# Eight head pairs as a deeper pipeline in the two attention mixers of a streaming encoder

## The edit

The order of the work in the mixers is changed; the SwiGLU blocks are as before. There are two tiles of scores in PSUM, used in turn, and the output product of the mixer is summed in other banks (`Y_MIX`). Three filler blocks now lie between the scores of a pair and its transposes, and none behind them: after the transposes of pair pp come the product with v of pair pp - 1 and the scores of pair pp + 1. The first scores come after six blocks, not seven. The blocks of v are moved to other places, the weights come in another order and to other slots, and an output half can be done in two steps (`kks`). In the last group both halves of row 0 do their first step, then both their second. ScalarE and VectorE follow the new order; in the stick-breaking mixer ScalarE makes the next pair's weights ahead of copying out the transposes.

```diff
@@ -67,31 +67,52 @@
 NORM_SCALE = [(2 * ALPHA, 4 * EPS), (ALPHA, EPS), (2 * ALPHA, 4 * EPS)] * DEPTH
 
 
+MIX_ORDER = ([("v", 0), ("v", 1), ("q", 0), ("k", 0), ("q", 1), ("k", 1), ("q", 2), ("k", 2), ("v", 2),
+              ("q", 3), ("k", 3), ("v", 3)] + [("o", g) for g in range(GROUPS)])
+
+FIRST_BLOCKS = [("v", 0, 0), ("v", 1, 0), ("v", 0, 1), ("v", 1, 1), ("q", 0, 0), ("k", 0, 0)]
+DURING = [[("q", 0, 1), ("k", 0, 1), ("q", 1, 0)],
+          [("k", 1, 0), ("q", 1, 1), ("k", 1, 1)],
+          [("q", 2, 0), ("k", 2, 0), ("q", 2, 1)],
+          [("k", 2, 1), ("v", 2, 0), ("v", 2, 1)],
+          [("q", 3, 0), ("k", 3, 0), ("q", 3, 1)],
+          [("k", 3, 1), ("v", 3, 0), ("o", 0, 0, 0)],
+          [("v", 3, 1), ("o", 1, 0, 0), ("o", 0, 0, 1), ("o", 1, 0, 1)],
+          [("o", 0, 1, 0), ("o", 1, 1, 0), ("o", 0, 1, 1), ("o", 1, 1, 1), ("o", 2, 0, 0)]]
+LAST_TURNED = [("o", 2, 0, 1)]
+LAST_OUT = [("o", 3, 0, 0), ("o", 3, 0, 1), ("o", 2, 1, 0), ("o", 2, 1, 1), ("o", 3, 1, 0)]
+BLOCKS = FIRST_BLOCKS + [todo for during in DURING for todo in during if todo[0] != "o"]
+OUTS = [todo for during in DURING for todo in during if todo[0] == "o"] + LAST_TURNED + LAST_OUT + [("o", 3, 1, 1)]
+
+
...
-MIX_SLOTS = [0, 1, 4, 2, 3] + [4, 0, 1, 2, 3] * 2 + [4]
+MIX_SLOTS = [0, 1, 4, 2, 3, 0, 4, 1, 2, 3, 4, 0, 1, 2, 3, 4]
 SLOT = (FFN_SLOTS + MIX_SLOTS + FFN_SLOTS) * DEPTH
 assert len(SLOT) == UNITS and len(FFN_SLOTS) == UNITS_FFN and len(MIX_SLOTS) == UNITS_MIX
 
 
+def uses_done(n):
+
+    for at in MIX_UNIT:
+        if at <= n < at + UNITS_MIX:
+            return at + RELEASED.index(MIX_ORDER[n - at]) + 1
+    return n + 1
+
+
...
-
-MIX_ORDER = ([("v", 0), ("v", 1), ("q", 0), ("k", 0), ("q", 1), ("k", 1)]
-             + [(what, g) for g in range(2, GROUPS) for what in "vqk"] + [("o", g) for g in range(GROUPS)])
-
-BLOCKS = [("v", 0, 0), ("v", 1, 0), ("v", 0, 1), ("v", 1, 1)]
-for group in range(GROUPS):
-    if group >= 2:
-        BLOCKS += [("v", group, 0), ("v", group, 1)]
-    BLOCKS += [(what, group, pair) for pair in range(2) for what in "qk"]
-FIRST_BLOCKS = 7
-
-
-
-AHEAD = [(6, 7), (8, 9), (10, 11), (12, 13), (14, None), (15, 16), (None, 17), (None, None)]
+AHEAD = [(5, 6), (7, 8), (9, None), (10, 11), (12, 13), (14, 15), (16, None), (17, None)]
 
 KEYS = 384
 SPANS = [(256, 384), (0, 256)]
...
@@ -162,13 +183,14 @@
         TILE = [psum[:, 2:4, :], psum[:, 0:2, :]]
         TURN = psum[:, 4, :]
         Y = [[psum[:, 5, :], psum[:, 6, :]], [psum[:, 7, :], psum[:, 3, :]]]
+        Y_MIX = [[psum[:, 7, :], psum[:, 2, :]], [psum[:, 3, :], psum[:, 1, :]]]
 
         def XT(piece):
 
             a, b = PIECES[piece]
             return psum[:, 4 + piece, 0:(b - a) * P]
 
-        SCORES = psum[:, 0:2, 0:KEYS]
+        SCORES = [psum[:, 0:2, 0:KEYS], psum[:, 5:7, 0:KEYS]]
         HEADOUT = psum[:, 4, 0:SEQ]
 
...
@@ -240,17 +262,7 @@
             if b == 0:
                 eng.wait_ge(proj_done, m * 3 * GROUPS + sum(x[2] == 0 for x in BLOCKS[:i + 1]))
             else:
-                eng.wait_ge(unit_used, MIX_UNIT[m] + MIX_ORDER.index((what, g)) + 1)
-
-        def fillers(pp):
-
-
-            o = [("o", g, r, half) for g in range(GROUPS) for r in range(ROWS) for half in range(2)]
-            if pp < PAIRS - 2:
-                at = FIRST_BLOCKS + 3 * pp
-                return (BLOCKS[at:at + 3] + o)[:3], 2
-            at = 4 * (pp - (PAIRS - 2)) + 1
-            return o[at:at + 4], 3
+                eng.wait_ge(unit_used, uses_done(MIX_UNIT[m] + MIX_ORDER.index((what, g))))
 
 
...
-            def half_block(r, half, d, n, count, ready=None):
+            def half_block(r, half, d, n, count, ready=None, y=Y, kks=(0, 1)):
 
                 s = SLOT[n]
                 rows, cols = slice(r * P, (r + 1) * P), slice(half * HALF, (half + 1) * HALF)
-                for kk in range(2):
+                for kk in kks:
                     k = 2 * d + kk
                     if ready:
                         ready(kk)
-                    last = three(Y[r][half], (hT_hi[:, k, rows], hT_lo[:, k, rows]),
+                    last = three(y[r][half], (hT_hi[:, k, rows], hT_lo[:, k, rows]),
                                  (as_rows(w_hi[s])[:, kk, cols], as_rows(w_lo[s])[:, kk, cols]),
                                  k == 0, k == 2 * count - 1)
                 return last
...
                 last.then_inc(proj_done if b == 0 else unit_used, 1)
 
-            def out_half(m, g, r, half):
+            def out_half(m, g, r, half, kks=(0, 1)):
 
                 n = MIX_UNIT[m] + 3 * GROUPS + g
-                if half == 0:
+                if (r, half) == (0, 0):
                     unit_ready(n)
+                if (g, r) == (0, 0) and half == 1:
+
+                    pe.wait_ge(proj_copied, (m + 1) * len(BLOCKS) - 1)
+                if (g, r, half) == (0, 1, 0):
+
+                    pe.wait_ge(proj_copied, (m + 1) * len(BLOCKS))
                 if (g, r, half) == (0, 1, 1):
 
-                    pe.wait_ge(proj_copied, (m + 1) * len(BLOCKS))
+                    pe.wait_ge(probsT_done, (m + 1) * PAIRS - 1)
 
                 last = half_block(r, half, g, n, GROUPS,
-                                  lambda kk: pe.wait_ge(headout_lo, m * PAIRS + 2 * g + kk + 1))
+                                  lambda kk: pe.wait_ge(headout_lo, m * PAIRS + 2 * g + kk + 1), Y_MIX, kks)
+                if kks == (0,):
+                    return
                 if (r, half) == (1, 1):
                     last.then_inc(unit_used, 1)
                 elif g == GROUPS - 1:
@@ -540,14 +560,14 @@
                 g, p = pp // 2, pp % 2
 
                 pe.wait_ge(proj_copied, m * len(BLOCKS) + BLOCKS.index(("k", g, p)) + 1)
-                if m * PAIRS + pp > 0:
-                    pe.wait_ge(probsT_done, m * PAIRS + pp)
+                if pp >= 2:
+                    pe.wait_ge(probsT_done, m * PAIRS + pp - 1)
                 q, k = qT[g % 2], kT[g % 2]
                 for r, (a, b) in enumerate(SPANS):
                     for h in range(2):
                         part = slice(h * HD, (h + 1) * HD)
-                        last = pe.matmul(SCORES[:, h, a:b], q[part, p, r * P:(r + 1) * P], k[part, p, 0:b - a],
-                                         start=True, stop=True)
+                        last = pe.matmul(SCORES[pp % 2][:, h, a:b], q[part, p, r * P:(r + 1) * P],
+                                         k[part, p, 0:b - a], start=True, stop=True)
                 last.then_inc(scores_done, 1)
 
...
@@ -577,28 +597,29 @@
                 proj_block(m, 1, t, TURN_BETWEEN_MIX)
                 transpose_x(t, 1, (2,))
                 proj_block(m, 2, t)
-                for i in range(3, FIRST_BLOCKS):
+                for i in range(3, len(FIRST_BLOCKS)):
                     proj_block(m, i)
+                scores(m, 0)
                 for pp in range(PAIRS):
-                    scores(m, pp)
-                    todo, turn = fillers(pp)
-                    for j, block in enumerate(todo):
-                        if j == turn:
-                            turn_probs(m, pp)
-                        if block[0] == "o":
-                            out_half(m, *block[1:])
+                    for todo in DURING[pp]:
+                        if todo[0] == "o":
+                            out_half(m, *todo[1:])
                         else:
-                            proj_block(m, BLOCKS.index(block))
-                    head_out(m, pp)
-                last_g = GROUPS - 1
-                out_half(m, last_g - 1, 0, 1)
+                            proj_block(m, BLOCKS.index(todo))
+                    turn_probs(m, pp)
+                    if pp > 0:
+                        head_out(m, pp - 1)
+                    if pp + 1 < PAIRS:
+                        scores(m, pp + 1)
+                for todo in LAST_TURNED:
+                    out_half(m, *todo[1:])
+                head_out(m, PAIRS - 1)
                 for half in range(2):
-                    out_half(m, last_g, 0, half)
-                for half in range(2):
-                    out_half(m, last_g - 1, 1, half)
-                out_half(m, last_g, 1, 0)
+                    out_half(m, GROUPS - 1, 0, half, kks=(0,))
+                for todo in LAST_OUT:
+                    out_half(m, *todo[1:], kks=(1,) if todo[1:3] == (GROUPS - 1, 0) else (0, 1))
                 finish((0, 1))
-                out_half(m, last_g, 1, 1)
+                out_half(m, GROUPS - 1, 1, 1)
                 finish((2,))
 
...
             def hi_unit(n):
                 if n < UNITS:
-                    hi_part(n, n % RAW, n // RAW + 1, SLOT[n], former(n))
+                    before = former(n)
+                    hi_part(n, n % RAW, n // RAW + 1, SLOT[n], None if before is None else uses_done(before))
 
...
             def copy_proj(m, i):
                 what, g, b = BLOCKS[i]
                 wait_block(act, m, i)
-                if g >= 2:
```

(86 more changed lines are left out.)

## The computation

```python
def reference(x, ...):
    for i in range(DEPTH):                       # 2 layers
        h = swiglu(x, ffn_w_gate[i, 0], ffn_w_up[i, 0], ffn_w_down[i, 0])
        x = layer_norm(ALPHA * x + 0.5 * h, ln_g[i, 0], ln_b[i, 0])
        if i % N_MIXERS == 0:
            y = chunked_rel_attention(x, w_qkv_a[j], w_o_a[j], rel_bias)
        else:
            y = stick_breaking_attention(x, w_qkv_b[j], w_o_b[j])
        x = layer_norm(ALPHA * x + y, ln_g[i, 1], ln_b[i, 1])
        h = swiglu(x, ffn_w_gate[i, 1], ffn_w_up[i, 1], ffn_w_down[i, 1])
        x = layer_norm(ALPHA * x + 0.5 * h, ln_g[i, 2], ln_b[i, 2])
...
    # the stick-breaking weights of one block of 128 queries
        z = jnp.einsum('bqhd,bkhd->bhqk', q_b, k_b) * scale
        log_beta = jnp.where(causal, jax.nn.log_sigmoid(z), -jnp.inf)
        log_1m_beta = jnp.where(causal, jax.nn.log_sigmoid(-z), 0.0)
        stick = lax.cumsum(log_1m_beta, axis=-1, reverse=True) - log_1m_beta
        a = jnp.exp(log_beta + stick)
        outs.append(jnp.einsum('bhqk,bkhd->bqhd', a, v_b))
```

## Baseline

| | |
|---|---|
| median of three executions | 997.62 us (997.26 to 997.72) |
| the profiled execution | 997.23 us, span 995.5 us |
| TensorE busy | 980.5 us, 98% of the span |
| TensorE weight loads, beside the products | 842.8 us, 85% |
| VectorE busy | 630.3 us, 63% |
| ScalarE busy | 491.6 us, 49% |
| GpSimd busy | 44.6 us, 4% |
| mean granted TensorE clock | 0.998 of full speed |

### Its profile

One profiled execution on the slowest core, in us unless ns is written; L12 is line 12 of the kernel. 1 busy time (PEld: TensorE's weight loads), 2 busy tenths in 40 slices (PEclk: granted clock), 3 DMA queues, 4 the chain that ended last, 5 costly groups with the idle time before them and its releaser, 6 DMA issues.

```text
span 995.5 us, 14574 instructions
## 1 busy us (share of the span) xinstructions
PE 980.5 (98%) x5638; PEld 842.8 (85%) x5638; DVE 630.3 (63%) x744; ACT 491.6 (49%) x627; POOL 44.6 (4%) x72
## 2 busy tenths in 40 slices
PE   9999999999999999999999999999999999999996
PEld 7888888899987888888888888889888688888885
DVE  5566674766557666674675666657576586666734
ACT  5555562357653455563255555534565435545530
POOL 1100000000001000000000000001121110000000
PEclk9999999999999999999999999999999999999999
DMA  9865556466632665557565655654554435655621
GB/s 318 272 190 179 200 189 239 164 186 223 203 122 89 210 200 178 196 184 253 169 197 161 191 185 196 254 178 155 179 196 140 127 122 176 196 181 185 224 97 43
DMA packets 136958, 182.90 MB, mean 184 GB/s; under 512 B 5936, under 2 KB 120784, under 8 KB 136912
## 3 DMA queue, kind: packets, MB, share of 16 engines
q1 hardware_dynamic: 134032, 173.56, 53.3%
q0 software_dynamic: 2592, 8.17, 2.6%
q10 hardware_dynamic: 288, 0.52, 0.2%
HBM read 181.16 MB, written 1.07 MB: 183 GB/s over the span
## 4 chain that ended last, share of the span: by engine, by line
PE 91%; DVE 5%; POOL 1%; issue 1%; ACT 1%; DMA 0%; POOLq 0%; SPq 0%; DVEq 0%
PE psum L423 30%; PE psum L425 15%; PE psum L368 14%; PE psum L369 13%; PE psum L370 13%; DVE stick L988 2%; PE psum L549 1%; PE psum L559 1%; POOL stick L1105 1%; PE psum L570 1%; PE psum L356 1%; DVE probs L995 1%; DVE stats L889 1%; DVE x L909 1%; DVE x L886 1%
## 5 line engine op out<-in xcount | busy, mean ns | idle before, releaser
L831 DVE TENSOR_TENSOR w_lo<-raw,w_hi 128x2048 fp32r<-128x2048 f32 x162 | 369.2, 2290 | 204.4 <-ACT w_hi L638 204.1
L423 PE MATMUL psum<-xT,w_hi 128*128 128x512 f32 x1280 | 452.9, 399 | 0.0
L425 PE MATMUL psum<-xT,w_lo 128*128 128x256 f32 x1280 | 359.5, 281 | 0.0
L638 ACT ACTIVATE w_hi<-raw 128x2048 fp32r<-128x2048 f32 x162 | 307.5, 1909 | 96.0 <-PE psum L370 83.0
L423 PEld LDWEIGHTS psum<-xT,w_hi 128*128 128x128 f32 x1280 | 240.5, 188 | 59.8
L425 PEld LDWEIGHTS psum<-xT,w_lo 128*128 128x128 f32 x1280 | 241.8, 189 | 0.2
L368 PE MATMUL psum<-w_hi,hT_hi 128*128 128x512 f32 x416 | 164.0, 394 | 0.0
L370 PE MATMUL psum<-w_hi,hT_lo 128*128 128x512 f32 x416 | 162.1, 390 | 0.0
L369 PE MATMUL psum<-w_lo,hT_hi 128*128 128x512 f32 x416 | 162.0, 389 | 0.0
L681 ACT ACTIVATE hT_hi<-hiddenT 128x256 f32 (+1 forms) x80 | 33.4, 418 | 198.3 <-DVE hiddenT L860 198.3
L368 PEld LDWEIGHTS psum<-w_hi,hT_hi 128*128 128x128 f32 x416 | 78.1, 188 | 17.4 <-issue 1.7
(11 more groups left out here) (81 smaller groups left out, 745.4 us busy)
## 6 DMA issues: line engine op xcount, KB each, us to landing
raw<-in_ffn_w_down SPq DMA_DIRECT2D x88, 512.0 KB, 4.3
raw<-in_ffn_w_gate SPq DMA_DIRECT2D x86, 512.0 KB, 4.0
raw<-in_ffn_w_up SPq DMA_DIRECT2D x86, 512.0 KB, 4.9
raw<-in_w_qkv_a SPq DMA_DIRECT2D x24, 512.0 KB, 4.7
raw<-in_w_qkv_b SPq DMA_DIRECT2D x24, 512.0 KB, 4.6
raw<-in_w_o_a SPq DMA_DIRECT2D x8, 512.0 KB, 4.3
raw<-in_w_o_b SPq DMA_DIRECT2D x8, 512.0 KB, 4.0
gain<-in_ln_g POOLq DMA_DIRECT2D x6, 512.0 KB, 3.8
```

Source lines behind the costliest of these rows:

```text
L423: pe.matmul(acc, as_gu(w_hi[s])[:, k, at:at + P], xT[:, kk, :, :], start=kk == 0, stop=False)
L425: last = pe.matmul(acc[:, 0:SEQ], as_gu(w_lo[s])[:, k, at:at + P], xT[:, kk, 0, :], start=False, stop=kk == KD - 1)
L638: act.activation(w_hi[slot][:], raw[raw_slot][:], ACT.Copy).then_inc(hi_done, 1)
L831: dve.tensor_tensor(w_lo[slot][:], raw[raw_slot][:], w_hi[slot][:], ALU.subtract).then_inc(lo_done, 1)
```

## Measured

The edit hardly moved the run time (-0.32%).

The changed kernel takes 994.44 us (median of 7 executions, 994.03 to 994.72) against 997.62 us: ratio 0.9968, 95% interval 0.9956 to 0.998, 3.2 us less. The profiled execution's span falls from 995.5 to 992.3 us.

What follows compares the result with a forecast made beforehand. The prediction took TensorE to bound both mixers, idle only in the second, waiting for stick weights. Its terms, -5.7 + 1.1 + 1.4 - 1.4 = -4.6 us, gave 993.2 us, between 991.0 and 996.0.

Steps and rivals of the forecast that it cites:

- four terms of the sum: Both mixers: waits for stick weights -5.7 us, first scores +1.1, mixer ends +1.4, fewer changes between kinds of product -1.4.
- The price: Second mixer's waits for stick weights: 4.1 us from 74.11 against 70.04 us, plus the first pair's 1.6 us, 5.7 us.
- missing cover: Second mixer: two filler blocks do not cover the stick chain; a third adds over 2 us and should end every wait.
- The first scores, said to cost 0.55 us in each mixer: Start of each mixer: TensorE waits for the 0.38 us copy of k and its signals, twice 0.55 us, 1.1 us.
- The end of the mixer, said to cost 0.7 us in each: Row 0's first-half statistics, 0.69 us, no longer hide; norm ends some 0.7 us later, 1.4 us for two mixers.
- One change of product kind less per pair, said to save 0.1 us in fourteen pairs: Transposes, product with v and scores stand together, saving one change per pair, estimated 0.1 us, 1.4 us over fourteen pairs.
- The way to a slower time: ScalarE's in-order work holds TensorE 0.5 us in each of sixteen pairs, 8 us: about 1000 us; chance of slower 0.04.

## Looking back

### Why the prediction was right, and the term that was wrong

The forecast was 993.2 us, 4.6 us less, in a range from 991.0 to 996.0; measured were 994.44 us, 3.2 us less. Direction and main cause were right; of the four terms of the sum one failed.

**Main cause of the outcome.** In the second mixer, the stick-breaking one, TensorE no longer waits for the stick weights. Before, that mixer took 5.89 us longer than the first, which does the same TensorE work (130.74 against 124.85 us); after, both take 126.1 us. The price had been read as 5.7 us, mostly from the difference of the two mixers in like work; 5.9 us is what went. It has two sources. With only one weight conversion moved in the kernel before (ahead of the first k copy, not ahead of the first sigmoid), 1.8 us went, all of it in the second mixer. The forecast had put this wait down to missing cover as well; its price (1.6 us) was near, its reason was not. Of the other 4.1 us most goes with the longer cover: with the transposes put back behind two fillers in the changed kernel, TensorE waited five times again, 2.6 us, and the second mixer was 3.23 us longer than the first, though there were two tiles of scores. The 0.9 us between 3.2 and 4.1 are not put down to a single part of the change. Whether a third filler could have been had with one tile was not tried.

**The first scores, said to cost 0.55 us in each mixer: right.** They stand right behind the block that makes their k, and TensorE idles 0.47 us for a copy of 0.38 us. With the scores one block later the kernel took 993.17 us and each mixer 0.54 us less.

**The end of the mixer, said to cost 0.7 us in each: right in size and in its reason, not in the place of the wait.** The first mixer, which had no wait for weights to lose, grew by 1.27 us; 0.54 us of it is the first scores, which leaves 0.73 us for the end. The forecast said that both halves of row 0 would end close together, so that the statistics of the first half no longer hide behind the second. The trace shows it: from the start of the second half's last product to VectorE's addition of that half it is 0.42 us before and 1.08 us after, with the statistics of the first half, 0.69 us, in between. The forecast also said that the loads for the transposes wait there already. That holds for row 1 only, where TensorE's wait rose from 0.38 to 0.72 us; ahead of row 0's transposes no load waited before, and they now wait 0.25 and 0.20 us. With one more half of the output product behind row 0, four and not three, and a bank of its own for the last product with v, the kernel took 993.15 us, each mixer about 0.56 us less, and both waits were as before the change. The half alone, without the extra bank, gave back 0.1 us in each mixer, as the last product then waited 0.4 us for VectorE.

**One change of product kind less per pair, said to save 0.1 us in fourteen pairs: wrong.** This is the 1.4 us by which the forecast was too low. Four pairs of the first mixer take 44.53 us before and 44.56 us after. The step had counted every change of kind as equal. In the trace a block right behind the transposes starts without a gap, while a block behind scores starts 0.33 us late, and one behind a product with v 0.17 us late. Before and after there is one such late return to a block per pair, and the change that was saved, from the transposes to a block, had no gap to save. With a filler put between the product with v and the scores there are two late returns, and four pairs took 45.33 us: 0.19 us more for each pair. That it is these returns that cost the time is inferred from the three stretches; the marked gaps do not add up to it. Without this term the forecast's sum is 3.2 us, as measured, and that it fits to the tenth is in part luck: the waits gave 0.2 us more than forecast, and a transfer at the start of the program took 0.16 us longer.

**The way to a slower time, ScalarE holding TensorE in every pair, did not come about.** In the changed kernel the sticks are ready between 0.7 and 3.6 us ahead of the transposes, and pairs 1 to 7 take 71.58 us in both mixers with TensorE busy throughout.

### What to carry to other kernels

Where two stages do the same work on the engine that bounds the kernel, the difference of their times in one trace is a better price for the waits than the sum of the wait rows. Here the rows gave 4.4 us, and 5.9 us went: the other 1.5 us stood in the second mixer as busy time of TensorE (125.97 against 124.47 us in the first). A deeper pipeline changes its two ends: look at what stands right ahead of its first item, and at whether results that one engine takes up in turn now come closer together than that engine needs for each. Before counting a saved switch between kinds of instruction, compare two stretches in which only that switch differs; the idle time marked beside it is not its price.

### What the hardware showed

GpSimd's select on the sticks took 1.73 us where VectorE was forming a low weight part beside it (726.44 to 728.17 us, beside a conversion from 725.40 to 727.68 us) and 0.64 us where it was not, for the same 128x512 elements, in the changed kernel:

```profile
704.96 0.64 POOL L1140 TENSOR_SCALAR_AFFINE_SELECT stick<-stick 128x512 f32<-128x512 f32 x1 [13.65 <-ACT stick L775]
...
725.40 2.28 DVE L863 TENSOR_TENSOR w_lo<-raw,w_hi 128x2048 fp32r<-128x2048 f32 x1
```

The Trainium skill, page "SBUF — State Buffer", section "Who interferes with whom", says that a VectorE instruction with two inputs in SBUF contends with a GpSimd instruction that reads SBUF; the trace agrees, with 1.73 against 0.64 us. From the start of this select to the finished sticks it took 5.06 us in this pair and 3.98 us in the pair whose select took 0.64 us. Only a part of that microsecond is the select's: VectorE was busy with the weight tile until 727.68 us, and its scan then waited another 0.53 us for the select.
